# Feed-forward up projection: 512-column products, halves summed on VectorE, taps and gate one unit behind

**Profile.** How to read it: one execution, slowest core, us unless ns; L and a number is a source line. 1 busy time by engine, 2 the same in 40 slices (tenths; PEclk the granted TensorE clock), 3 DMA queues, 4 the chain that set the end, 5 groups by cost and what they waited for, 6 DMA issues and landing times.

```text
span 1272.0 us, 20850 instructions
## 1 busy us (share of the span) xinstructions
PE 1245.2 (98%) x8496; PEld 1103.3 (87%) x8496; DVE 815.2 (64%) x1218; ACT 725.5 (57%) x1154; POOL 127.3 (10%) x145
## 2 busy tenths in 40 slices
PE   6999999999999999999999999999999999999998
PEld 6988799998889898888888888988998888888886
DVE  6785678886456666664666446878655655666544
ACT  6766575655367545644766336554355644666433
POOL 6000002121000000000112000102700000011001
PEclk9999999999999999999999999999999999999999
DMA  9533455655545634543565545642213554465550
GB/s 329 185 113 124 128 176 179 197 169 196 182 166 179 202 132 140 187 163 107 172 193 182 215 165 176 189 133 84 101 36 103 191 171 126 144 195 198 198 199 34
DMA packets 142753, 205.44 MB, mean 162 GB/s; under 512 B 3778, under 2 KB 119874, under 8 KB 142658
## 3 DMA queue, kind: packets, MB, share of 16 engines
q1 hardware_dynamic: 142658, 204.11, 48.9%
HBM read 203.05 MB, written 1.05 MB: 160 GB/s over the span
## 4 chain that ended last, share of the span: by engine, by line
PE 86%; DVE 7%; ACT 4%; issue 2%; POOL 1%; DVEq 0%; POOLq 0%; ACTq 0%
PE ps L375 27%; PE ps L312 24%; PE ps L2002 9%; PE ps L397 5%; PE ps L2003 5%; PE ps L1812 2%; PE ps L2253 2%; DVE weights_lo L291 2%; PE ps L1813 1%; PE ps L2318 1%; PE ps L1828 1%; PE ps L1850 1%; DVE split_arena L580 1%; PE ps L821 1%; PE ps L549 1%
## 5 line engine op out<-in xcount | busy, mean ns | idle before, releaser
L291 DVE TENSOR_TENSOR weights_lo<-weights,weights_hi 128x1024 fp32r<-128x1024 f32 x379 | 468.2, 1252 | 208.9 <-ACT weights_hi L288 206.1
L288 ACT ACTIVATE weights_hi<-weights 128x1024 fp32r<-128x1024 f32 x379 | 396.6, 1057 | 225.0 <-PE ps L375 177.9
L312 PE MATMUL ps<-split_arena,weights_hi 128*128 128x256 f32 x1776 | 327.2, 287 | 3.7 <-DVE split_arena L580 1.9
L312 PEld LDWEIGHTS ps<-split_arena,weights_hi 128*128 128x128 f32 x1776 | 276.8, 192 | 11.8 <-issue 9.2
L375 PE MATMUL ps<-weights_hi,split_arena 128*128 128x512 f32 x992 | 273.2, 392 | 1.8 <-DVE weights_lo L291 1.2
L312 PE MATMUL ps<-split_arena,weights_lo 128*128 128x256 f32 x888 | 251.5, 283 | 0.0
L375 PEld LDWEIGHTS ps<-weights_hi,split_arena 128*128 128x128 f32 x992 | 184.6, 188 | 41.5 <-DVE weights_lo L291 2.0
L2002 PE MATMUL ps<-split_arena,weights_hi 128*128 128x512 f32 x512 | 178.4, 393 | 1.3 <-DVE split_arena L580 1.3
L312 PEld LDWEIGHTS ps<-split_arena,weights_lo 128*128 128x128 f32 x888 | 170.3, 192 | 0.0
L375 PE MATMUL ps<-weights_lo,split_arena 128*128 128x512 f32 x496 | 153.9, 390 | 0.0
L2003 PE MATMUL ps<-split_arena,weights_lo 128*128 128x256 f32 x512 | 143.6, 280 | 0.0
(11 more groups left out here) (410 smaller groups left out, 1598.6 us busy)
## 6 DMA issues: line engine op xcount, KB each, us to landing
weights<-in_mlp_w SPq DMA_DIRECT2D x64, 1024.0 KB, 5.3
weights<-in_w_up SPq DMA_DIRECT2D x22, 1024.0 KB, 5.1
weights<-in_c_w_in SPq DMA_DIRECT2D x16, 1024.0 KB, 5.5
weights<-in_w_in SPq DMA_DIRECT2D x13, 1024.0 KB, 7.8
weights<-in_ab_w_in SPq DMA_DIRECT2D x12, 1024.0 KB, 5.2
weights<-in_w_down SPq DMA_DIRECT2D x11, 1024.0 KB, 4.9
weights<-in_xa_wv SPq DMA_DIRECT2D x8, 1024.0 KB, 4.9
weights<-in_xa_wq SPq DMA_DIRECT2D x8, 1024.0 KB, 5.1
```

Source lines behind the costliest of these rows:

```text
L288: act.activation(h, r, ACT.Copy).then_inc(s_hi, 1)
L291: dve.tensor_tensor(l, r, h.bitcast(F32), ALU.subtract).then_inc(s_lo, 1)
L312: mm = pe.matmul(o, w[:, k, :], x[:, k, :], start=(k == 0 and i == 0), stop=(k == DC - 1 and i == 2))
```

**Old kernel.**

| what | us |
|---|---|
| median of 3 runs | 1276.96 (1274.36 to 1277.71) |
| the profiled execution's own time | 1274.11 |
| its span, first to last instruction | 1272.0 |
| TensorE busy in the span | 1245.2 (98%) |
| VectorE busy | 815.2 (64%) |
| ScalarE busy | 725.5 (57%) |
| GpSimd busy | 127.3 (10%) |
| up projection on TensorE, first to last product | 170.15 to 297.54 |
| TensorE goes on in the down projection after a wait | 306.17 |

**Reference program.**

```python
def conv_gated_mlp(h, w_up, conv_w, conv_b, w_down):   # h: (1, 256, 1024), w_up: (1024, 5632)
    u = h @ w_up
    S = u.shape[1]
    up = jnp.pad(u, ((0, 0), (CONV_WIDTH - 1, 0), (0, 0)))
    c = conv_b
    for j in range(CONV_WIDTH):                        # CONV_WIDTH = 3
        c = c + conv_w[j] * up[:, j:j + S]
    gate, val = jnp.split(c, 2, axis=-1)               # 2816 each
    return (jax.nn.silu(gate) * val) @ w_down          # w_down: (2816, 1024)
```

**Modification.** For each k of a part, one product of 512 columns (high weights by both activation parts) and one of 256 columns (low weights by the high part) take the place of three products of 256. A part now fills a whole bank: the lower half holds W_hi H_hi + W_lo H_hi, the upper half W_hi H_lo. A unit takes two banks, and three pairs of banks (0 to 5) take turns. ScalarE copies the two upper halves to `US`, a view of `HN` in SBUF, and VectorE adds the two lower halves into it. The filter taps read `US` instead of PSUM and run one unit later than the sum; SiLU, the gate, the high part and the low part each move to a later unit, and after the loop each engine has one more unit's work to do. The waits for the two key products that lie in banks 4 and 5 (`xk_a`, `xk_d`) move from the down projection to unit 2; the down projection waits for the sum of unit 20.

```diff
@@ -1187,15 +1187,35 @@
         GF = view(72 * 256, (2, 2, T))
         NUP = 2 * (D_FF // 256)
 
+        US = HN[:, :, :].rearrange("p t (b n) -> p (t b) n", b=2).rearrange("p a (c n) -> p a c n", c=2)
+
+        def up_banks(u, h):
+            b = G + 2 * (u % 3)
+            return PS[:, b:b + 2, T * h:T * (h + 1)]
+
         def up_pe():
             def free(u):
-                if u >= 4:
-                    pe.wait_ge(named("up_conv"), u - 3)
+                if u >= 3:
+                    pe.wait_ge(named("up_sum"), u - 2)
                 elif u == 0:
                     pe.wait_ge(s_x, 4)
+                elif u == 2:
+                    pe.wait_ge(named("xk_a"), 1)
+                    pe.wait_ge(named("xk_d"), 1)
 
             for u in range(NUP):
-                cols_unit("up", u, HT, G + u % 4, free, turned(3, pe))
+                free(u)
+                for f in range(2):
+                    p = first_part[first_unit["up"] + u] + f
+                    pe.wait_ge(s_lo, p + 1)
+                    _r, wh, wl = part_views(p)
+                    bank = G + 2 * (u % 3) + f
+                    for k in range(DC):
+                        if u == 0 and f == 0:
+                            turned(3, pe)(k)
+                        pe.matmul(PS[:, bank, :], wh[:, k, :], HT_BOTH[:, :, k, :], start=(k == 0), stop=False)
+                        mm = pe.matmul(PS[:, bank, 0:T], wl[:, k, :], HT[0][:, k, :], start=False, stop=(k == DC - 1))
+                    mm.then_inc(s_used, 1)
                 if u == 3:
                     ple_p_pe()
 
@@ -1213,21 +1233,31 @@
                 act.wait_ge(named("up_g"), j + 1)
                 act.activation(GT[0][:, 2 * j:2 * j + 2, :], GF[:, j % 2, :, :], ACT.Copy).then_inc(named("up_gh"), 1)
 
+            def first_tap(u):
+                if u >= 4:
+                    act.wait_ge(named("up_g"), (u - 4) // 2 + 1)
+                act.wait_ge(named("up_sum"), u + 1)
+                for f in range(2):
+                    c = conv_cols[:, up_tile(u, f), :]
+                    ins = act.activation(CS[:, u % 4, f, :], US[:, u % 4, f, :], ACT.Identity,
+                                         bias=c[:, 3:4], scale=c[:, 2:3])
+                ins.then_inc(named("up_tap"), 1)
+
             for u in range(NUP):
                 cols_done(act, "up", u)
                 if u >= 4:
-                    act.wait_ge(named("up_g"), (u - 4) // 2 + 1)
-                for f in range(2):
-                    c = conv_cols[:, up_tile(u, f), :]
-                    ins = act.activation(CS[:, u % 4, f, :], PS[:, G + u % 4, f * T:(f + 1) * T], ACT.Identity,
-                                         bias=c[:, 3:4], scale=c[:, 2:3])
-                ins.then_inc(named("up_tap"), 1)
-                if u % 2:
-                    silu(u // 2)
-                elif u >= 2:
-                    high(u // 2 - 1)
+                    act.wait_ge(named("up_conv"), u - 3)
+                act.activation(US[:, u % 4, :, :], up_banks(u, 1), ACT.Copy).then_inc(named("up_b"), 1)
+                if u:
+                    first_tap(u - 1)
+                if u % 2 == 0 and u >= 2:
+                    silu(u // 2 - 1)
+                elif u >= 3:
+                    high((u - 3) // 2)
                 if u == 4:
                     ple_p_act()
+            first_tap(NUP - 1)
+            silu(NUP // 2 - 1)
             high(NUP // 2 - 1)
 
         def up_dve():
@@ -1236,24 +1266,34 @@
                 dve.tensor_tensor(GT[1][:, 2 * j:2 * j + 2, :], GF[:, j % 2, :, :],
                                   GT[0][:, 2 * j:2 * j + 2, :].bitcast(F32), ALU.subtract).then_inc(named("up_gl"), 1)
 
-            for u in range(NUP):
-                cols_done(dve, "up", u)
-                if u % 2 == 1 and u >= 3:
-                    low((u - 3) // 2)
+            def taps(u):
                 dve.wait_ge(named("up_tap"), u + 1)
                 for tap in (1, 0):
                     lag = 2 - tap
                     for f in range(2):
                         c = conv_cols[:, up_tile(u, f), :]
                         ins = dve.scalar_tensor_tensor(
-                            out=CS[:, u % 4, f, lag:T], in0=PS[:, G + u % 4, f * T:(f + 1) * T - lag],
+                            out=CS[:, u % 4, f, lag:T], in0=US[:, u % 4, f, 0:T - lag],
                             scalar=c[:, tap:tap + 1], in1=CS[:, u % 4, f, lag:T], op0=ALU.mult, op1=ALU.add)
-                        if not (tap == 0 and f == 1):
-                            if tap == 1 and f == 1:
-                                dve_then(ins)
+                        if tap == 1 and f == 1:
+                            dve_then(ins)
                 ins.then_inc(named("up_conv"), 1)
+
+            for u in range(NUP):
+                cols_done(dve, "up", u)
+                dve.wait_ge(named("up_b"), u + 1)
+                dve.tensor_tensor(US[:, u % 4, :, :], up_banks(u, 0), US[:, u % 4, :, :],
+                                  ALU.add).then_inc(named("up_sum"), 1)
+                if u:
+                    dve.wait_ge(named("up_sum"), u)
+                    taps(u - 1)
+                if u % 2 == 0 and u >= 4:
+                    low((u - 4) // 2)
                 if u == 4:
                     ple_p_dve()
+            low(NUP // 2 - 2)
+            dve.wait_ge(named("up_sum"), NUP)
+            taps(NUP - 1)
             low(NUP // 2 - 1)
 
         def up_pool():
@@ -1268,8 +1308,7 @@
         def down_pe():
             def banks_free():
                 pe.wait_ge(named("p_l"), 1)
-                pe.wait_ge(named("xk_a"), 1)
-                pe.wait_ge(named("xk_d"), 1)
+                pe.wait_ge(named("up_sum"), NUP - 1)
             rows_product("down", chunk(GT), FF_TILES, ready=lambda k: pe.wait_ge(named("up_gl"), k // 2 + 1),
                          base=A, free=banks_free)
```

**After the run.** About level: a run takes 0.21% more time than it did.

The changed kernel takes 1278.13 us (median of 22 runs, 1274.17 to 1281.96), the kernel before 1275.12 in the same comparison (22 runs, 1271.57 to 1278.44): a ratio of 1.0021 with a 95% interval of 1.0011 to 1.0030, some 2.7 us more (1.4 to 3.8); the two medians themselves lie 3.0 apart. The profiled execution after took 1279.43 us, its span is 1277.6.

A forecast was written before the change was run, and what follows sets the result against it. The prediction took TensorE, busy for 98% of the span, to bound the kernel. Its terms, -4.68 + 3.52 + 1.74 = +0.58 us on a median of 1276.96, gave 1277.5 us, range 1272.2 to 1281.5.

The forecast's parts named there:

- VectorE keeps the pace: Up projection: VectorE works 10.81 us of a unit pair's 11.10, 0.29 to spare, so TensorE sets the pace.
- Taps from SBUF: Up projection: taps reading SBUF instead of PSUM take 478 ns for 256 columns either way, so 0.
- The new waits: Up projection: added waits between engines; four new ones per pair on VectorE cost 0 to 0.5 us, 0.1 taken.
- the walk: Up projection: VectorE's steps through one pair of units, timed from ScalarE's copy, 10.81 us of 11.10.
- The end of the stage: Last up unit to part 3 of down: TensorE waits 3.94 us instead of 0.42, 3.52 us lost.
- The pace of the pair: Up projection: a unit takes 5.548 us instead of 5.760, saving 4.68 us over 22 units.
- The clock: TensorE's wait before part 3 of down: the granted clock falls, costing 1.74 us (bounds 0 and 1.74).
- The hidden end: Start of down: part 3 split as early as before or wait under some 0.9 us; 1272.3 us, chance 0.11.
- VectorE as the bound: Up projection: a gate holds up taps as well, a pair costs 11.91 us; 1285.6 us, chance 0.13.
- The pair without a gain: Up projection: a unit stays at 5.76 us and only the loss is left; 1282.2 us, chance 0.04.

The follow-up runs named there:

- filled kernel: Changed kernel with ScalarE's and VectorE's splits of down parts 3, 4 and 5 set between the up stage's last steps: 1270.42 us, ratio 0.9971.
- unaltered second run: The changed kernel once more, nothing altered: 1278.96 us, ratio 1.0036 against the kernel before.
- shifted kernel: The filled kernel with idle products of 64, 72, 80, 96 and 40 columns behind up units 5, 8, 11, 14 and 17: 1272.3 us, one run.
- kernel with 256-column products: Changed kernel with high weights as two products of 256 columns instead of one of 512 for seven of eight chunks: 1278.69 us, ratio 1.0034.

**Why the prediction was right or wrong.**

The forecast, no difference beyond some 0.3%, held: 1277.5 was predicted, 1278.13 measured, with the forecast's mechanism. That the two numbers lie so close is luck in two ways. The 1276.96 that the forecast starts from was the median of three runs, and 22 runs put it at 1275.12: of the difference that counts, 0.58 was predicted and 2.7 measured, clear of zero. And two terms of the sum were off and a third was missing, all in the same direction: 5.4 us in the profiles where the sum said 0.58. That the ratio of the times is worth only 2.7 us is not something that the prediction knew.

- *VectorE keeps the pace*: right. Bare work per pair 10.86 (10.81 predicted), 1.71 late in the odd unit (1.67), no wait of TensorE in the stage. Its busy share is 97% once the stage runs evenly (21.88 of 22.60 us from 223.0 to 245.6), as predicted; over 180 to 295 us it is 93%, because VectorE still waits for copies and splits in the first units.
- *Taps from SBUF*: right. In the up stage after they take as long as from PSUM in the earlier trace rows, so that the Trainium skill's rule ("VectorE: DVE Perf Modes", The TRN2 errata), which would have made them shorter, does not hold here (VectorE's groups by shape):

```profile
L1275 DVE SCALAR_TENSOR_TENSOR arena<-normed,conv_cols,arena 128x254 f32<-128x254 f32 x40 | 17.6, 480 | 0.7
L1275 DVE SCALAR_TENSOR_TENSOR arena<-normed,conv_cols,arena 128x255 f32<-128x255 f32 x40 | 17.5, 476 | 3.1 <-ACT arena L1242 3.1
```

- *The new waits* (`up_b`, `up_sum`, `up_conv`): right. If the other terms of the walk are right, they cost VectorE no more than the 0.05 between 10.81 and 10.86.
- *The end of the stage*: right, step by step. Taps of unit 20, low part and taps of unit 21 start 2.29, 3.99 and 4.59 us behind the start of the last copy (predicted 2.28, 3.97, 4.58), down goes on at 12.15 (12.13). 3.56 us lost, 3.52 predicted. The filled kernel shows the other half: with part 3 split earlier the wait is gone.
- *The pace of the pair*: the term that was mis-sized. The sum took 5.548 us for a unit from the first mlp layer and 4.68 us for the stage; it was 5.655 and 2.34. The row was read rightly, but it stood for one of two rhythms, and "the same instructions" was no reason for the same pace. The shifted kernel shows both inside one stage. Half the gain went here.
- *The first mlp layer*: the term that was missing. Its code is unchanged, and I gave it no term; with the change it runs in the other rhythm, 1.63 us. The unaltered second run repeats it and the filled kernel, with the same products at other moments, has 5.55 again.
- *The clock*: the mechanism was right, the size was off: 2.54 instead of 1.74, and 1.74 was also the upper end. I had taken the price from the kernel's first transposes, during which the granted clock was 1.00: no row shows that their 1.74 has to do with the clock. Nor does a wait of this length settle where the clock falls: with 256-column products it was still full after 3.9 us and fell only behind the restart. The three kernels that fell put it at 46 to 47% of the time that TensorE works at half level, and that time is set by when the fall and the rise come. The trace of before had nearer rows, which I overlooked: in the attention the clock falls at 77.3 and rises at 80.7, and of two pieces of 24 products in the chain the first is longer (two stretches of the clock, columns as in the earlier trace rows, and the chain):

```profile
77.00:78.00 1.00, 0.87 (x5) 0.90 (x6) 1.00 (x3) 0.08 (x1) 0.00 (x0) 0.66 0.00 0
...
80.00:81.00 1.00, 1.00 (x8) 1.00 (x7) 0.95 (x3) 1.00 (x6) 0.00 (x0) 0.64 1.08 383
```

```profile
77.13 4.61 PE ps L821 x24
...
82.60 2.87 PE ps L821 x24
```

  The difference is 1.74 again (1.50 against the same piece at full clock, last section), but beside the granted clock it reads as a share, 1.50 of 3.4 us, and a share has no upper end at 1.74.
- *The rivals.* The hidden end, 1272.3, is what the filled kernel makes of the change: 0.9971, that is 3.7 us less (4.68 predicted, in the slower rhythm). VectorE as the bound works as described, first as lateness at the end: the kernel with one more add shows it, its 0.71 us being more than a pair had to spare. That a gate holds up taps was not seen, since in these kernels a gate starts only when the taps end; it was not tried. The pair without a gain is the kernel with 256-column products: 5.3 us more than before by the prediction, 4.3 (2.8 to 5.9) measured.

What stays open: what makes the two rhythms, in TensorE or between it and what it reads, and why a given start leads to one of them. 64 and 80 columns left the pace as it was, 72, 96 and 40 changed it; no run tells a rule. I also can't say from these runs why the times of kernel before and kernel after lie 2.7 us apart and not 5.8; the fall of the clock near 77 us, present in both profiled executions, explains nothing of it. One part the single runs do show: the six of the 22 after whose mean granted clock was 0.995, the profiled one among them, took 1279.14 to 1281.96 us, the five with 0.998 took 1274.17 to 1276.84. So the profiled execution stands for those with most time at the lower level. Why the profiled one before lies under its median stays open.

**What to carry to other kernels.**

A pace read from one stage is one sample: look for a second stage or a second profile with the same pair of instructions before you multiply it by a hundred, and carry the difference as a bound. A software pipeline that goes one step deeper pays at its end, there also in clock, and other work for the same engines, set between the last steps, took both costs away here. A fall of the clock is priced by the time that TensorE works at the lower level, here 44 to 47% of it, and 14 products without use in the gap avoided it here.

**What the hardware showed unexpectedly.**

- A stream of alternating 512- and 256-column products runs at 0.347 or 0.353 us a pair, each with a weight load; an idle product of 72, 96 or 40 columns switched it, one of 64 or 80 did not (one run, the 72 also in a second kernel). With the order turned round it was 0.350 (5.59/16).
- The clock's fall is not tied to a fixed delay behind the last product: 2.6 us in the changed kernel's profile and 2.95 in that of its second run; with the 256-column products the clock was still full 3.9 us after it, and fell when TensorE had been at work again for 0.6 us.
- Beside a wait of only 1.7 us the clock fell in five of eleven profiled executions and not in the other six: near 77 us 24 products took 4.61 us in the kernel before, and 3.11 in the kernel with one idle product, whose code there is the same (chain of the latter):

```profile
77.16 3.11 PE ps L821 x24
```
